# Forget gates in fp32 by four column tiles, and running sums by quarter, in a hybrid decoder layer

## The chip, the cores and the metric

The kernel runs on the 8 cores of one Trainium2 chip. Each core makes 128 of the 1,024 output rows; the cores do not talk to each other. The metric is the device time of the slowest core in microseconds (us). Before the change the median of 3 runs is 309.33 us (309.08 to 310.62).

On each core TensorE (PE in the rows, its weight load PEld), VectorE (DVE), ScalarE (ACT), GpSimd (POOL) and SyncE (SP) run queues of their own, which wait for one another by semaphores only.

## The reference

```python
hn = rmsnorm(h, mix_pre_norm)                  # 1024 x 1024
q, k, v, f_logit, g = split(hn @ w_in)         # 512, 512, 512, 8, 1024 columns
log_f = log_sigmoid(f_logit + b_forget)        # 1024 tokens x 8 heads
c = cumsum(log_f, axis=tokens)
s = (q @ k.T) / 8 + c[:, None] - c[None, :]    # per head, causal
att = softmax(s) @ v
gm = u * (tril(w_s) @ layernorm(vv) + b_s)     # u, vv = gelu(g)
h = h + rmsnorm([rmsnorm(att), rmsnorm(gm)] @ w_out)
h = h + rmsnorm((silu(a) * b) @ w_ffn_out)     # a, b = rmsnorm(h) @ w_ffn_in
h = h + sigmoid(rmsnorm(h) @ w_ple_gate) * rmsnorm(p @ w_ple)
```

A core needs keys, values and forget gates of all tokens up to its own 128, and everything else for its own 128 only. The tokens are rolled so that the own chunk is always the last of eight; a mask (`keep`, `penalty`) takes out the ones that lie after it.

## The kernel before

Weights come in units of 128 x 1,024 fp32 (512 KB). Each is split by ACT into a high part (L793, a copy to fp32r) and by DVE into a low part (L1087, or L401 on POOL for five units), and a product is three matmuls (L423 to L425: high by high, low by high, high by low). There are four places for split units (`w_split`), so the high part of unit n waits until PE has used unit n-4 (`unit_used`). `unit_ready` is PE's wait for the low part. Raw units wait in a ring of four places, and later in places that the inputs, keys and values leave free; SP loads them in one fixed order, each as soon as the unit before it in its place is split.

Every order below is written out by hand in the code.

- **Keys.** For each k of eight blocks of input rows, PE multiplies the input (`xs`) with the key weights into eight PSUM banks (four head pairs by two halves of the tokens). This runs in passes: banks 0 to 3 while the input arrives, then banks 4 and 5, then 6 and 7. One bank and one k is a key group of three matmuls.
- **Forget gates.** `forget(k)` is done between the groups of the first pass: four matmuls of 512 columns into banks 4 and 5, with a high and a low part of the eight weight columns side by side (`wf_split`, 40 columns). ACT takes the low rows out (L835), DVE adds them (L1126), and the second pass waits for that (`f_taken`), since it needs the banks.
- **Row scale.** `sum_by_token` adds squares by token (L484), ACT and DVE make the inverse root (`x_rstd`), `spread_rstd` makes it a row on all partitions (L492, fp32), and ACT copies it to `rstd_row` (L841). DVE then scales each key bank (`scale_keys`, L1138), ACT takes the high part of the scaled keys (`high_keys`, L849), and DVE the low part (`split_keys`, L1149). The value products come after the last key pass and need the low part of unit U_V, which on DVE stands behind the scales and splits of banks 0 to 5.
- **Running sums.** On 8 partitions by 1,024 tokens: logit (L1175), three ACT functions (L860 to L862), then min, scan and scale on DVE (L1181 to L1185). POOL stores the eight rows to DRAM (L367) and reads each back on 128 partitions (`bias`, 512 KB a head, L332); there are five places for eight rows.
- **Attention.** Own products for gMLP (`U_GV`), queries (`U_Q`) and gMLP (`U_GU`) follow the values, then the heads. For head n DVE adds `bias` to the scores and takes the least (L1226), ACT takes exp, PE turns the result (L606), ACT and DVE move it, PE multiplies with the values (L615). In DVE's queue the low parts of the output weights stand between the heads, and at n = 3 the product with `gain_mix` (L1257), which PE waits for at head 4 (L621). POOL issues, after five bias rows: `p_raw`, then it waits for the low part of the last unit that is loaded to an input place, then `gain_mix`, then the bias rows of heads 5 to 7.

## Time and profile before

| | us |
|---|---|
| median of 3 runs (lowest, highest) | 309.33 (309.08, 310.62) |
| profiled execution, device time | 309.42 |
| its span, slowest core (core 0) | 307.2 |
| spans of the others | 299.3 to 305.9 |
| PE busy | 283.9 (92%) |
| DVE busy | 221.1 (72%) |
| ACT busy | 201.1 (65%) |
| POOL busy | 38.8 (13%) |
| chain that ended last | PE 76%, DVE 9%, DMA 5%, ACT 4% |

The page is of the core with the longest span. The profiled execution lasted 2.2 us longer than that span (309.42 to 307.2). The page's 40 slices are of 7.7 us each: PE is at 9 tenths from the third slice on, but for slice 20 (3 tenths), slices 24 to 27 (4, 7, 8 and 8) and the last. The chain has one transfer in it that is not at the start: `bias<-c_scratch` with 3%.

### The profile page before, as it was taken

What the parts mean: (1) busy time and instruction counts of PE and PEld (TensorE: products, weight loads), DVE (VectorE), ACT (ScalarE), POOL (GpSimd) and SP (SyncE); (2) the same over time, 40 slices, a digit from 0 to 9 for tenths busy, and PEclk for the clock granted to TensorE, in tenths of its full rate; (3) what the DMA queues carried; (4) which work ended last, traced back from release to release, by engine and by line L of the source; (5) the groups of instructions that cost most, each with busy time, mean ns of one, the idle gap of its engine ahead of it and who ended that gap; (6) DMA issues with size and microseconds to landing.
All of it is one profiled execution on the core that took longest, in us unless ns stands there. A gap on an engine that the chain in (4) does not pass through costs nothing.

```text
span 307.2 us, 3854 instructions; the slowest of 8 cores (299.3 to 307.2 us)
## 1 busy us (share of the span) xinstructions
PE 283.9 (92%) x1427; PEld 231.0 (75%) x1427; DVE 221.1 (72%) x248; ACT 201.1 (65%) x265; POOL 38.8 (13%) x46
## 2 busy tenths in 40 slices
PE   6899999999999999999399947889999999999994
PEld 5577788888888888889299735568887888888674
DVE  0889519937530059884575798889998999998885
ACT  2968316644512589965273943798889888888892
POOL 3120200000040000004044093300000000000042
PEclk9799999999999999999779995999999999999999
DMA  6999400042159996106967999999999999999201
GB/s 156 325 307 340 152 2 0 1 138 87 52 147 231 287 284 235 70 0 106 264 247 243 291 301 349 330 354 343 332 314 327 337 356 336 326 316 367 119 1 68
DMA packets 24514, 67.89 MB, mean 221 GB/s; under 512 B 2232, under 2 KB 8376, under 8 KB 24496
## 3 DMA queue, kind: packets, MB, share of 16 engines
q1 hardware_dynamic: 21936, 59.29, 59.1%
q0 software_dynamic: 2272, 7.83, 9.2%
q10 hardware_dynamic: 288, 0.52, 0.7%
q8 instruction: 11, 0.18, 0.2%
q14 instruction: 7, 0.06, 0.1%
HBM read 67.08 MB, written 0.56 MB: 220 GB/s over the span
## 4 chain that ended last, share of the span: by engine, by line
PE 76%; DVE 9%; DMA 5%; ACT 4%; issue 3%; POOL 1%; DVEq 0%; ACTq 0%
PE ps L423 22%; PE ps L425 21%; PE ps L424 21%; DMA bias<-c_scratch 3%; PE ps L615 2%; DMA head<-x_head 2%; ACT w_split L793 2%; DVE y_both L1307 2%; DVE w_split L1087 2%; PE ps L606 1%; DVE y_both L1293 1%; PE ps L475 1%; PE ps L473 1%; DVE h L1320 1%; POOL w_split L401 1%
## 5 line engine op out<-in xcount | busy, mean ns | idle before, releaser
L1087 DVE TENSOR_TENSOR w_split<-raw_late,w_split 128x1024 fp32r<-128x1024 f32 x55 | 65.6, 1221 | 5.4 <-ACT w_split L793 3.2
L1087 DVE TENSOR_TENSOR w_split<-raw,w_split 128x1024 fp32r<-128x1024 f32 x37 | 46.9, 1279 | 30.7 <-ACT w_split L793 30.2
L793 ACT ACTIVATE w_split<-raw_late 128x1024 fp32r<-128x1024 f32 x60 | 62.3, 1058 | 4.1 <-PE ps L425 4.1
L793 ACT ACTIVATE w_split<-raw 128x1024 fp32r<-128x1024 f32 x37 | 38.9, 1058 | 24.0 <-PE ps L425 22.1
L423 PE MATMUL ps<-w_split,h_t 128*128 128x512 f32 (+1 forms) x112 | 44.5, 398 | 1.9 <-POOL w_split L401 1.2
L425 PE MATMUL ps<-w_split,h_t 128*128 128x512 f32 (+1 forms) x112 | 42.6, 381 | 0.0
L424 PE MATMUL ps<-w_split,h_t 128*128 128x512 f32 (+1 forms) x112 | 42.5, 379 | 0.0
L423 PE MATMUL ps<-w_split,xs 128*128 128x512 f32 x88 | 34.4, 390 | 0.0
L425 PE MATMUL ps<-w_split,xs 128*128 128x512 f32 x88 | 34.3, 389 | 0.0
L424 PE MATMUL ps<-w_split,xs 128*128 128x512 f32 x88 | 34.2, 389 | 0.0
L401 POOL TENSOR_TENSOR w_split<-raw_late,w_split 128x1024 fp32r<-128x1024 f32 x5 | 13.3, 2661 | 114.8 <-ACT w_split L793 114.8
L423 PEld LDWEIGHTS ps<-w_split,h_t 128*128 128x128 f32 x112 | 21.4, 191 | 7.9 <-issue 1.7
L423 PE MATMUL ps<-xs,w_split 128*128 128x512 f32 x62 | 25.0, 403 | 0.0
L424 PE MATMUL ps<-xs,w_split 128*128 128x512 f32 x62 | 24.7, 398 | 0.0
L425 PE MATMUL ps<-xs,w_split 128*128 128x512 f32 x62 | 24.6, 397 | 0.0
L425 PEld LDWEIGHTS ps<-w_split,h_t 128*128 128x128 f32 x112 | 21.4, 191 | 4.2
L424 PEld LDWEIGHTS ps<-w_split,h_t 128*128 128x128 f32 x112 | 21.4, 191 | 3.2
L425 PEld LDWEIGHTS ps<-w_split,xs 128*128 128x128 f32 x88 | 16.5, 188 | 3.5
L423 PEld LDWEIGHTS ps<-w_split,xs 128*128 128x128 f32 x88 | 16.5, 188 | 3.4
L424 PEld LDWEIGHTS ps<-w_split,xs 128*128 128x128 f32 x88 | 16.5, 188 | 3.3
L902 ACT ACTIVATE probs<-probs,neg_max 128x1024 f32<-128x1024 f32 x8 | 9.2, 1151 | 12.9 <-DVE neg_max L1226 12.9
L423 PE MATMUL ps<-w_split,hid_t 128*128 128x512 f32 x44 | 17.3, 394 | 0.0
(212 smaller groups left out, 506.9 us busy)
## 6 DMA issues: line engine op xcount, KB each, us to landing
raw_late<-weights SPq DMA_DIRECT2D x60, 512.0 KB, 12.5
raw<-weights SPq DMA_DIRECT2D x37, 512.0 KB, 11.1
bias<-c_scratch POOLq DMA_DIRECT2D x8, 512.0 KB, 13.1
raw_late<-x_t SPq DMA_DIRECT2D x7, 512.0 KB, 13.0
raw_x<-weights SPq DMA_DIRECT2D x6, 512.0 KB, 14.1
raw<-weights ACTq DMA_DIRECT2D x2, 256.0 KB, 6.8
ws<-ws_t POOLq DMA_DIRECT2D x1, 512.0 KB, 8.3
x_own<-x SPq DMA_DIRECT2D x1, 512.0 KB, 6.8
```

What stands on the lines that cost most here:

```text
L401: pool.tensor_tensor(w[:, 1, :], raw[RAW[AT["w", u]][0]], w[:, 0, :].bitcast(fp32), ALU.subtract).then_inc(pool_split, 1)
L423: nc.tensor.matmul(bank, a_high, b_high, start=first, stop=False)
L424: nc.tensor.matmul(bank, a_low, b_high, start=False, stop=False)
L425: return nc.tensor.matmul(bank, a_high, b_low, start=False, stop=last)
L473: nc.tensor.matmul(rows[0:LOW_AT + HEADS], wf_split[:, k, :], xs[:, tok, 0, k, :], start=k == 0, stop=False, skip_group_check=True)
L475: mm = nc.tensor.matmul(rows[0:HEADS], wf_split[:, k, 0:HEADS], xs[:, tok, 1, k, :], start=False, stop=k == KT - 1, skip_group_check=True)
L606: mm = nc.tensor.transpose(ps[:, 4 + half, kb % 4 * P:(kb % 4 + 1) * P], probs[hd % 3][:, kb * P:(kb + 1) * P], ident[:, :])
L615: mm = nc.tensor.matmul(ps[:, 6, ch], probs_t[hd % 2][:, kb, :], values_sb[:, kb, ch], start=kb == 0, stop=kb == CHUNKS - 1)
L793: ins = act.activation(as_slot(slot, w_split[n % SPLIT_SLOTS][:, 0, :]), raw[slot], ACT.Copy)
L902: act.activation(probs[hd % 3][:, :], probs[hd % 3][:, :], ACT.Exp, scale=-1.0, bias=neg_max[:, hd:hd + 1], accum_out=row_sum[:, hd:hd + 1 ...
L1087: ins = dve.tensor_tensor(as_slot(slot, w[:, 1, :]), raw[slot], as_slot(slot, w[:, 0, :].bitcast(fp32)), ALU.subtract)
L1307: dve.scalar_tensor_tensor(out=dst[:, quarter], in0=rows[:, quarter], scalar=scale[:, 0:1], in1=residual[:, quarter], op0=ALU.mult, op1=AL ...
```

## The change

- The forget gates are one fp32 product: weights times the pre-norm gain in 32 columns (`wf_gained`, made by POOL), raw input rows as the moving side, and for each k four matmuls of 256 columns, one for each quarter of the tokens, each at a column tile of its own (`tile_position=(0, 32 g)`), into bank 6. So head h of quarter g is partition 32 g + h.
- The logits, functions and running sums are on 128 partitions by 256 tokens. Sums start anew in each quarter; a 128 x 128 matrix (`earlier`) times the last column adds up the quarters before (`carry_sums`), between the first and the second unit of `U_GV`. DVE adds the carry behind the low parts of `U_GV`, and PE waits for the result (`c_ready`) ahead of `U_Q`.
- The key passes are banks 0 to 4, then 5, 7 and 6 one by one. The row scale is spread in two halves, both through bank 7, after k = 1 and k = 4 of the second pass.
- POOL issues all eight bias rows ahead of `gain_mix`. ACT waits for the stored sums ahead of the queries, not ahead of the values.

```diff
-K_PASSES = (range(0, 4), range(4, 6), range(6, 8))
-F_BANK, SUM_BANK = 4, 6
+K_ORDER = (0, 1, 2, 3, 4, 5, 7, 6)
+K_PASSES = ((0, 1, 2, 3, 4), (5,), (7,), (6,))
+F_BANK, SUM_AT, SPREAD_BANK = 6, 256, 7
+QUARTER, ROWS = TOKENS // 4, 32
 COLUMNS = KT + GROUPS
 SQUARES = 3
-LOW_AT = 32
...
-        return (t + 2) % 8
+        return (2, 3, 4, 5, 0, 1, 7, 6)[t]
...
+            pool.tensor_tensor(wf_gained[:, :, 0:HEADS], wf_raw, cols[:, 0:KT].unsqueeze(2).broadcast_to([P, KT, HEADS]),
+                               ALU.mult).then_inc(wf_ready, 1)
...
+            pool.wait_ge(x_summed, 1)
+            pool.dma_start(earlier[:, :], earlier_t).then_inc(earlier_in, 16)
+            pool.dma_start(keep[:, :], reach[0]).then_inc(keep_in, 16)
+            pool.dma_start(penalty[:, :], reach[1]).then_inc(penalty_in, 16)
             pool.wait_ge(c_ready, 1)
-            pool.dma_start(c_scratch, f_c[0:HEADS, :]).then_inc(c_stored, 16)
-            pool.wait_ge(c_stored, 16)
+            for g in range(4):
+                pool.dma_start(c_scratch[:, g * QUARTER:(g + 1) * QUARTER], f_c[ROWS * g:ROWS * g + HEADS, :]
+                               ).then_inc(c_stored, 16)
+            pool.wait_ge(c_stored, 64)
             pool.wait_ge(k_split, 16)
             for hd in range(HEADS):
                 if hd == len(bias):
 
                     pool.wait_ge(unit_used, V_DONE)
                     pool.dma_start(p_raw[:, :, :], p_t).then_inc(p_in, 16)
-
-                    pool.wait_ge(split_made, LAST_IN_X + 1)
-                    row(gain_mix, gains[G_MIX:G_MIX + 1, :], gain_mix_in)
                 if hd >= len(bias):
                     pool.wait_ge(scored, hd - len(bias) + 1)
                 row(bias[hd % len(bias)], c_scratch[hd:hd + 1, :], bias_in[hd % len(bias)])
+            pool.wait_ge(split_made, LAST_IN_X + 1)
+            row(gain_mix, gains[G_MIX:G_MIX + 1, :], gain_mix_in)
             row(gain_post, gains[G_POST:G_POST + 1, :], gain_post_in)
...
-                for c in range(2):
-                    tok = slice(4 * c, 4 * c + 4)
-                    rows = ps[:, F_BANK + c, :].rearrange("p (c t) -> p c t", c=4)
-                    nc.tensor.matmul(rows[0:LOW_AT + HEADS], wf_split[:, k, :], xs[:, tok, 0, k, :],
-                                     start=k == 0, stop=False, skip_group_check=True)
-                    mm = nc.tensor.matmul(rows[0:HEADS], wf_split[:, k, 0:HEADS], xs[:, tok, 1, k, :],
-                                          start=False, stop=k == KT - 1, skip_group_check=True)
-                if k == KT - 1:
-                    mm.then_inc(f_done, 1)
+                for g in range(4):
+                    if k == 0:
+                        tokens = first_tokens(g // 2)[:, g % 2 * QUARTER:(g % 2 + 1) * QUARTER]
+                    else:
+                        tokens = raw[RAW[AT["x", k]][0]][:, g * QUARTER:(g + 1) * QUARTER]
+                    mm = nc.tensor.matmul(ps[ROWS * g:ROWS * (g + 1), F_BANK, 0:QUARTER], wf_gained[:, k, :], tokens,
+                                          start=k == 0, stop=k == KT - 1, skip_group_check=True, tile_position=(0, ROWS * g))
+                if k == 0:
+                    mm.then_inc(first_forgot, 1)
...
-            def spread_rstd():
+            def spread_rstd(half):
 
                 pe.wait_ge(x_rstd_ready, 1)
-                for t in range(CHUNKS):
-                    mm = nc.tensor.matmul(ps[:, SUM_BANK + t // 4, t % 4 * P:(t % 4 + 1) * P],
+                if half == 1:
+                    pe.wait_ge(rstd_row_ready, 1)
+                for n in range(4):
+                    t = 4 * half + n
+                    mm = nc.tensor.matmul(ps[:, SPREAD_BANK, n * P:(n + 1) * P],
                                           x_rstd[:, t:t + 1].broadcast_to([P, P]), ident[:, :], start=True, stop=True)
                 mm.then_inc(rstd_spread, 1)
...
-                keys_of(k, unit_ready(U_K + k // 2), (1, 3) if k == 0 else K_PASSES[0])
-
-            pe.wait_ge(f_taken, 1)
+                keys_of(k, unit_ready(U_K + k // 2), (1, 3, 4) if k == 0 else K_PASSES[0])
+
             for k in range(KT):
                 keys_of(k, w_split[k // 2], K_PASSES[1])
-                if k == 0:
-                    spread_rstd()
-
-            pe.wait_ge(rstd_row_ready, 1)
+                if k == 1:
+                    spread_rstd(0)
+                if k == 4:
+                    spread_rstd(1)
+
+            pe.wait_ge(rstd_row_ready, 2)
             for k in range(KT):
-                mm = keys_of(k, w_split[k // 2], K_PASSES[2])
+                keys_of(k, w_split[k // 2], K_PASSES[2])
+
+            pe.wait_ge(f_scaled, 4)
+            for k in range(KT):
+                mm = keys_of(k, w_split[k // 2], K_PASSES[3])
...
+            def carry_sums(n):
+                if n != 0:
+                    return
+                pe.wait_ge(v_out, 2)
+                pe.wait_ge(earlier_in, 16)
+                pe.wait_ge(c_summed, 1)
+                nc.tensor.matmul(ps[:, 3, 0:1], earlier[:, :], f_c[:, QUARTER - 1:QUARTER], start=True, stop=True
+                                 ).then_inc(carried, 1)
+
             pe.wait_ge(v_out, 1)
-            local(U_GV, 4, 2, own)
+            local(U_GV, 4, 2, own, carry_sums)
+            pe.wait_ge(c_ready, 1)
             pe.wait_ge(v_out, 2)
             local(U_Q, 4, 3, own)
...
-            act.wait_ge(rstd_spread, 1)
-            act.activation(rstd_row[:, :].rearrange("p (b c) -> p b c", b=2), ps[:, SUM_BANK:SUM_BANK + 2, :], ACT.Copy
-                           ).then_inc(rstd_row_ready, 1)
+            for half in range(2):
+                act.wait_ge(rstd_spread, half + 1)
+                act.activation(rstd_row[:, half * BANK:(half + 1) * BANK], ps[:, SPREAD_BANK, :], ACT.Copy
+                               ).then_inc(rstd_row_ready, 1)
...
-            for b in range(6):
+            for b in K_ORDER[:7]:
                 high_keys(b)
             high_units(U_V + 2)
-            high_keys(6)
-            high_keys(7)
+            high_keys(K_ORDER[7])
             high_units(U_V + 4)
...
-            act.wait_ge(c_stored, 16)
...
+            act.wait_ge(c_stored, 64)
...
-            dve.wait_ge(f_low_made, 1)
-            dve.tensor_tensor(f_z[0:HEADS, :].rearrange("p (b c) -> p b c", b=2), ps[0:HEADS, F_BANK:F_BANK + 2, :],
-                              f_low[0:HEADS, :].rearrange("p (b c) -> p b c", b=2), ALU.add).then_inc(f_taken, 1)
...
+            def scale_forgets(g):
+                rows = slice(ROWS * g, ROWS * (g + 1))
+                dve.tensor_tensor(f_z[rows, :], ps[rows, F_BANK, 0:QUARTER], rstd_row[rows, g * QUARTER:(g + 1) * QUARTER],
+                                  ALU.mult).then_inc(f_scaled, 1)
 
             dve.wait_ge(rstd_row_ready, 1)
             scale_keys(0)
-            dve.wait_ge(f_taken, 1)
-            dve.tensor_tensor(f_z[0:HEADS, :], f_z[0:HEADS, :], rstd_row[0:HEADS, :], ALU.mult).then_inc(f_scaled, 1)
-            for b in range(1, 4):
-                scale_keys(b)
-                split_keys(b - 1)
+            dve.wait_ge(rstd_row_ready, 2)
+            for g in range(4):
+                scale_forgets(g)
+            for n in range(1, 4):
+                scale_keys(n)
+                split_keys(n - 1)
             split_keys(3)
-
             scale_keys(4)
+            split_keys(4)
             scale_keys(5)
-            split_keys(4)
             split_keys(5)
+            scale_keys(7)
+            split_keys(7)
             low_units(U_V + 2)
             scale_keys(6)
-            scale_keys(7)
             low_units(U_V + 3)
             split_keys(6)
-            split_keys(7)
-
-            z, ln, c_row = f_z[0:HEADS, :], f_ln[0:HEADS, :], f_c[0:HEADS, :]
-            dve.wait_ge(f_scaled, 1)
+
+            dve.wait_ge(f_scaled, 4)
             dve.wait_ge(bf_in, 16)
-            dve.tensor_scalar(z, z, bf_col[0:HEADS, 0:1], None, ALU.add).then_inc(f_logit, 1)
+            dve.tensor_scalar(f_z[:, :], f_z[:, :], bf_col[:, 0:1], None, ALU.add).then_inc(f_logit, 1)
             low_units(U_V + 4)
 
 
             dve.wait_ge(f_ln_ready, 1)
             dve.wait_ge(f_logit, 1)
-            step(dve.scalar_tensor_tensor(out=ln, in0=z, scalar=0.0, in1=ln, op0=ALU.min, op1=ALU.subtract))
+            step(dve.scalar_tensor_tensor(out=f_ln[:, :], in0=f_z[:, :], scalar=0.0, in1=f_ln[:, :], op0=ALU.min,
+                                          op1=ALU.subtract))
             dve.wait_ge(keep_in, 16)
-            step(dve.tensor_tensor_scan(c_row, keep[0:HEADS, :], ln, 0.0, ALU.mult, ALU.add))
+            dve.tensor_tensor_scan(f_c[:, :], keep[:, :], f_ln[:, :], 0.0, ALU.mult, ALU.add).then_inc(c_summed, 1)
+
+            low_units(U_GV + 4)
+            dve.wait_ge(carried, 1)
+            step(dve.tensor_copy(carry[:, :], ps[:, 3, 0:1]))
+            step(dve.tensor_scalar(f_c[:, :], f_c[:, :], carry[:, 0:1], -float(HEAD_DIM) ** 0.5, ALU.add, ALU.mult))
             dve.wait_ge(penalty_in, 16)
-            dve.scalar_tensor_tensor(out=c_row, in0=c_row, scalar=-float(HEAD_DIM) ** 0.5, in1=penalty[0:HEADS, :],
-                                     op0=ALU.mult, op1=ALU.add).then_inc(c_ready, 1)
+            dve.tensor_tensor(f_c[:, :], f_c[:, :], penalty[:, :], ALU.add).then_inc(c_ready, 1)
```

DVE in the key stage of the kernel before, from the scale of bank 4 on (`k_raw` are scaled keys, `w_split_49` and `w_split_50` the first two value units):

```order
L1138 TENSOR_TENSOR k_raw_122<-ps,rstd_row 128x512 [waits k_split,k_high,k_done]
L1138 TENSOR_TENSOR k_raw_123<-ps,rstd_row 128x512 [waits k_split,k_high,k_done]
L1149 TENSOR_TENSOR keys_73<-k_raw_122,keys_73 64x512 [waits k_high,k_scaled]
L1149 TENSOR_TENSOR keys_74<-k_raw_122,keys_74 64x512 [waits k_high]
L1149 TENSOR_TENSOR keys_73<-k_raw_123,keys_73 64x512 [waits k_high,k_scaled]
L1149 TENSOR_TENSOR keys_74<-k_raw_123,keys_74 64x512 [waits k_high]
L1087 TENSOR_TENSOR w_split_49<-raw_53,w_split_49 128x1024 [waits high_made]
L1087 TENSOR_TENSOR w_split_50<-raw_54,w_split_50 128x1024 [waits high_made]
L1138 TENSOR_TENSOR k_raw_124<-ps,rstd_row 128x512 [waits k_split,k_high,k_done]
L1138 TENSOR_TENSOR k_raw_125<-ps,rstd_row 128x512 [waits k_split,k_high,unit_used]
```

and of the changed kernel, from the same place:

```order
L1157 TENSOR_TENSOR k_raw_124<-ps,rstd_row 128x512 [waits k_split,k_high,k_done]
L1169 TENSOR_TENSOR keys_73<-k_raw_124,keys_73 64x512 [waits k_high,k_scaled]
L1169 TENSOR_TENSOR keys_74<-k_raw_124,keys_74 64x512 [waits k_high]
L1157 TENSOR_TENSOR k_raw_125<-ps,rstd_row 128x512 [waits k_split,k_high,k_done]
L1169 TENSOR_TENSOR keys_73<-k_raw_125,keys_73 64x512 [waits k_high,k_scaled]
L1169 TENSOR_TENSOR keys_74<-k_raw_125,keys_74 64x512 [waits k_high]
L1157 TENSOR_TENSOR k_raw_126<-ps,rstd_row 128x512 [waits k_split,k_high,k_done]
L1169 TENSOR_TENSOR keys_75<-k_raw_126,keys_75 64x512 [waits k_high,k_scaled]
L1169 TENSOR_TENSOR keys_76<-k_raw_126,keys_76 64x512 [waits k_high]
L1109 TENSOR_TENSOR w_split_49<-raw_53,w_split_49 128x1024 [waits high_made]
L1109 TENSOR_TENSOR w_split_50<-raw_54,w_split_50 128x1024 [waits high_made]
L1157 TENSOR_TENSOR k_raw_127<-ps,rstd_row 128x512 [waits k_split,k_high,unit_used]
```

Ahead of the low part of the first value unit there now stand three scales and six splits in the order scale, split, split, where there were two scales and four splits.

PE in the second key pass of the kernel before (L492 spreads the row scale, L423 to L425 are a key group), from bank 5 at k = 0 on:

```order
L423 MATMUL ps<-xs,w_split_49 128x512
L424 MATMUL ps<-xs,w_split_49 128x512
L425 MATMUL ps<-xs,w_split_49 128x512
L492 MATMUL ps<-ident,x_rstd 128x128 [waits x_rstd_ready]
L492 MATMUL ps<-ident,x_rstd 128x128 x7
L423 MATMUL ps<-xs,w_split_49 128x512
L424 MATMUL ps<-xs,w_split_49 128x512
L425 MATMUL ps<-xs,w_split_49 128x512
```

and of the changed kernel, from k = 1 of its second pass:

```order
L430 MATMUL ps<-xs,w_split_49 128x512
L431 MATMUL ps<-xs,w_split_49 128x512
L432 MATMUL ps<-xs,w_split_49 128x512
L502 MATMUL ps<-ident,x_rstd 128x128 [waits x_rstd_ready]
L502 MATMUL ps<-ident,x_rstd 128x128 x3
L430 MATMUL ps<-xs,w_split_50 128x512
L431 MATMUL ps<-xs,w_split_50 128x512
L432 MATMUL ps<-xs,w_split_50 128x512
```

The first half of the spread now stands after two key groups of the second pass, where the whole stood after two. Behind it the changed kernel has 6 + 8 + 8 = 22 key groups and the second half of the spread; the kernel before had 14 + 16 = 30 groups.

POOL of the kernel before, from the last of the first five bias rows on:

```order
L332 DMA bias_95<-c_scratch 128x1024
L374 DMA p_raw<-p_t 128x256 [waits unit_used]
L332 DMA gain_mix<-gains 128x1024 [waits split_made]
L332 DMA bias_91<-c_scratch 128x1024 [waits scored]
L332 DMA bias_92<-c_scratch 128x1024 [waits scored]
L332 DMA bias_93<-c_scratch 128x1024 [waits scored]
```

and of the changed kernel, from the same row:

```order
L335 DMA bias_98<-c_scratch 128x1024
L382 DMA p_raw<-p_t 128x256 [waits unit_used]
L335 DMA bias_94<-c_scratch 128x1024 [waits scored]
L335 DMA bias_95<-c_scratch 128x1024 [waits scored]
L335 DMA bias_96<-c_scratch 128x1024 [waits scored]
L335 DMA gain_mix<-gains 128x1024 [waits split_made]
```

`gain_mix` stood ahead of the last three bias rows and now stands behind them.

## Rows read from the trace of the kernel before

**Rows 1.** Cores view: span and mean granted TensorE clock of each core.

```profile
core 0: 307.2 us, clock 0.972
core 1: 300.0 us, clock 0.988
```

**Rows 2.** Windows of core 0: stretch, its length, each engine busy (instructions), granted clock, DMA share, GB/s.

```profile
150.00:162.00 12.00, 9.75 (x61) 8.94 (x62) 10.10 (x13) 8.50 (x14) 3.81 (x2) 0.72 0.67 236
...
152.25:156.95 4.70, 4.70 (x20) 4.02 (x20) 2.90 (x5) 3.25 (x6) 0.00 (x0) 0.52 1.02 413
```

**Rows 3.** Timeline of core 0 around the gap: start, length, instruction, count [idle before and releaser].

```profile
138.16 0.53 POOL L332 DMA_DIRECT2D gain_mix<-gains  x1 [28.28 <-DVE w_split L1087]
...
138.68 1.57 POOL L332 DMA_DIRECT2D bias<-c_scratch  x3
...
145.04 1.89 PE L615 MATMUL ps<-values_sb,probs_t 128*128 128x64 f32 x16
149.22 1.22 DVE L1226 CUSTOM_DVE_ANT_0 probs<-ps,bias 128x1024 f32<-128x1024 f32 x1 [7.88 <-DMA bias<-c_scratch]
...
152.25 1.11 PE L621 MATMUL ps<-ident,gv 128*128 128x128 f32 x4 [5.32 <-DVE gv L1257]
```

**Rows 4.** DMA view, single issues: KB each, us to landing.

```profile
gain_mix<-gains POOLq DMA_DIRECT2D x1, 512.0 KB, 6.2
...
bias<-c_scratch POOLq DMA_DIRECT2D x1, 512.0 KB, 10.5
...
c_scratch<-f_c POOLq DMA_DIRECT2D x1, 32.0 KB, 2.1
```

**Rows 5.** Timeline of core 1, the same gap.

```profile
147.12 0.66 PE L621 MATMUL ps<-ident,gv 128*128 128x128 f32 x4 [1.80 <-DVE gv L1257]
```

**Rows 6.** Timeline of core 0, PE: one set of forget products, then four key groups.

```profile
28.00 0.40 PE L473 MATMUL ps<-xs,wf_split 128*40 128x512 f32 x1
...
28.94 0.40 PE L423 MATMUL ps<-xs,w_split 128*128 128x512 f32 x1
...
31.69 0.40 PE L473 MATMUL ps<-xs,wf_split 128*40 128x512 f32 x1
```

**Rows 7.** Timeline of core 0, PE: the fp32 products that spread the row scale.

```profile
43.13 1.95 PE L492 MATMUL ps<-ident,x_rstd 128*128 128x128 f32 x16
44.84 0.48 PE L423 MATMUL ps<-xs,w_split 128*128 128x512 f32 x1
```

**Rows 8.** Timeline of core 0, ACT in the key stage.

```profile
45.12 1.03 ACT L841 ACTIVATE rstd_row<-ps 128x1024 f32<-128x1024 f32 x1 [5.76 <-PE ps L492]
...
52.94 1.29 ACT L849 ACTIVATE keys<-k_raw 64x512 fp32r<-64x512 f32 x2 [0.87 <-DVE k_raw L1138]
...
59.16 2.02 ACT L793 ACTIVATE w_split<-raw 128x1024 fp32r<-128x1024 f32 x2
```

**Rows 9.** Timeline of core 0, DVE in the key stage.

```profile
47.92 0.67 DVE L1138 TENSOR_TENSOR k_raw<-ps,rstd_row 128x512 f32<-128x512 f32 x1
...
55.80 1.29 DVE L1138 TENSOR_TENSOR k_raw<-ps,rstd_row 128x512 f32<-128x512 f32 x2
57.26 2.84 DVE L1149 TENSOR_TENSOR keys<-k_raw,keys 64x512 fp32r<-64x512 f32 x4 [0.17 <-ACT keys L849]
60.25 2.36 DVE L1087 TENSOR_TENSOR w_split<-raw,w_split 128x1024 fp32r<-128x1024 f32 x2
```

**Rows 10.** Timeline of core 0, PE: the first value product.

```profile
65.35 0.39 PE L423 MATMUL ps<-w_split,xs 128*128 128x512 f32 x1
```

**Rows 11.** Timeline of core 0 from the end of the values to the first score.

```profile
109.33 0.54 POOL L374 DMA_DIRECT2D p_raw<-p_t  x1 [19.17 <-PE ps L425]
...
119.95 1.12 ACT L882 ACTIVATE q_rows<-ps,x_rstd 128x1024 f32<-128x1024 f32 x1 [0.29 <-PE ps L425]
...
110.17 1.23 DVE L1087 TENSOR_TENSOR w_split<-raw,w_split 128x1024 fp32r<-128x1024 f32 x1 [9.65 <-ACT w_split L793]
...
127.50 1.22 DVE L1226 CUSTOM_DVE_ANT_0 probs<-ps,bias 128x1024 f32<-128x1024 f32 x1
```

90 lines of the change are left out of this document (46 added, 44 removed).

## The prediction

> **What bounds the kernel now.** I read the cores first: core 0 needs 307.2 us, core 1 needs 300.0 [rows 1], so two cores that run one program are 7 us apart. Then the page's 40 slices: PE is at 9 tenths from the third slice to the one that ends at 146 us and again in the feed-forward part, with the stretch between them thinner. The windows show that stretch: from 150 to 162 us PE is busy for 9.75 of 12 us at a granted clock of 0.72 [rows 2]. The timeline shows what lies there. On core 0 PE stands for 5.32 us in front of L621, which needs `gv` from DVE; DVE had waited 7.88 us for a bias row, and that row was issued at 138.68, since POOL came to it only at 138.16, behind `gain_mix` [rows 3]. It took 10.5 us to land, `gain_mix` 6.2 [rows 4]. On core 1 PE's wait is 1.80 us [rows 5]. So up to 145 us PE is the bound, then the late bias row is, and behind it PE, DVE and the weight stream in turn.
>
> **The forget gates on PE.** Before, one set of four matmuls takes 28.94 - 28.00 = 0.94 us, and a key group (31.69 - 28.94) / 4 = 0.687 us [rows 6]. Eight sets are 7.5 us, all on PE's full stretch. Now a set is four fp32 products of 256 columns. An fp32 product is two instructions; sixteen of 128 columns took 44.84 - 43.13 = 1.71 us [rows 7], 0.107 us each, so 0.214 for 256 columns. No row has matmuls in column tiles. If all eight instructions of a set follow one another, a set is 1.71 us and eight are 13.7: 6.2 us more than before. If the four tiles run side by side, a set is 0.43 us and eight are 3.4: 4.1 us less. I take what lies between: the two instructions of a tile one after the other, the second beside the first of the next tile, five steps of 0.214, 1.07 us a set and 8.6 in all, **+1.1 us**. The rows favour neither end, since the serial one is all they show but none of them had a chance to overlap.
>
> The Trainium skill (TensorE: Matmul & The Clock Gate, Part 3 on packing small matmuls) says that matmuls in different column groups run at the same time, and has 2.38 times for three tiles. No run here shows it yet; scaled to four tiles (3.2 times) it would make a set 0.54 us, an estimate from that page, and the term -3.2.
>
> **The key stage.** PE's key work is the same 64 groups, but how much of it is left behind the row scale is not. Before, the spread ended at 44.84 and the first value product ran at 65.35 [rows 7, 10]: 30 groups. DVE went through its scales and splits without a real gap and finished the low parts of the first two value units at 62.6 [rows 9], 2.7 us ahead of PE; the first of them was ready at 61.4. Now let zero be the end of the first half of the spread.
> - PE: 22 groups by 0.687 and half a spread (0.86) bring it to the values at **16.0**.
> - DVE has bank 0 early, but the four forget scales need the second half of the row: three groups (2.06), half a spread (0.86), 0.28 to ACT's start (45.12 behind 44.84 [rows 7, 8]), about 0.6 for half of its 1.03 copy: 3.8. Four scales of 256 columns: 1,024 columns take 1.2 (half of 2.36) and 512 take 0.67 [rows 9], so about 0.43 each: 5.5.
> - Banks 1 to 3 are scaled and 0 to 3 split as before, which ran from 47.92 to 55.80 [rows 9], 7.9 us: 13.4.
> - Banks 4 and 5: now each split comes right behind its scale, so DVE waits for ACT's first copy (half of 1.29 [rows 8]). Scale 0.67, copy 0.65, about 0.1 of signals, split 1.42 (half of 2.84 [rows 9]): 2.85 each, 19.1.
> - Bank 7 is scaled at 19.8. ACT copies it (1.29), then takes the high part of the first value unit, which now stands behind bank 7's keys (1.0, half of 2.02 [rows 8]): 22.2. Low part on DVE (1.2, half of 2.36 [rows 9]): **23.4**.
>
> PE wants that unit at 16.0 and gets it at 23.4: a new wait of **7.4 us** ahead of the values. It does not depend on the forget gates, which lie ahead of zero. Queued behind it on PE is everything else; nothing that PE waits for later comes sooner for it, so it moves the end one for one. A wait of 5.32 us is followed by a granted clock of 0.52 over 4.70 us of full work [rows 2, 3], which is 4.70 x 0.48 = 2.3 us of lost work. Behind 7.4 us I take **2.1 us**. The bounds: no loss as on core 1, whose wait was 1.80 [rows 5], and 2.3. The wait itself I bound by 5.5 (if signals and copies overlap better) and 8.5.
>
> **Removed from ACT and DVE.** The copy of the low rows, their sum and the wide work on 8 partitions lie beside PE's full stretch: nothing. The spread is later by the groups that stand ahead of it, and PE had the scale in hand long before.
>
> **The running sums.** Let E be the end of the values, 109.33 [rows 11]. The carry product runs behind the first gMLP unit (two groups, 1.37) at E + 1.6. DVE's low part at 110.17 [rows 11] ends at E + 2.1; a copy of one column and two passes of 256 columns (0.43 each) end at E + 3.2. PE asks for it at E + 5.7, so no wait. DVE is full from there to the first score at 127.50 [rows 11] but for 0.3 us gaps, so its 1.1 us of new work comes out as some **0.5 us** there. The four stores leave POOL until E + 5.4 and land 2.1 us (as now) to 6.2 us (as `gain_mix`, the shortest of the large ones) later [rows 4]: E + 7 to E + 11, against ACT's need at 119.95, E + 10.6 [rows 11]. The first bias row then lands 6.2 to 10.5 us on [rows 4], E + 14 to E + 21, against E + 18.2. These are close; I take no wait of size, and keep 4 us as the other end.
>
> **The bias rows first.** Rows 5 to 7 are now issued when scores 0 to 2 are done, near 129 to 134 in the old time, instead of 138.68. The 5.32 us of PE's wait go, and with them the 2.3 us of slow clock: **-7.6 us on core 0**. What is late next is `gain_mix`, which leaves at the same time as before (138.16, since it waits for the same low part) and lands at 144.4 if the rows ahead of it are through. DVE would reach the product with it near 144 and PE L621 at 146.9 (145.04 and 1.89 [rows 3]). If the queue is still full, DVE waits: I take 0.5 us, of 0 to 4. On core 1 only its 1.80 us go.
>
> **The sum**, against the profiled execution (309.42, 2.2 above its span). Core 0: 307.2 + 1.1 + 7.4 + 2.1 + 0.5 - 7.6 + 0.5 = 311.2. Core 1: 300.0 + 1.1 + 9.5 + 1.0 - 1.8 = 309.8. The slowest is core 0, with 2.2 around it 313.4, 4.0 more than 309.42. On the median of 309.33: **313.3 us**.
>
> **The rivals.**
> - *The four tiles run one after the other*, and the rest is as above. For it: every fp32 row here is serial. Against: nothing in the trace. Five more us: 318.4. Chance 0.22.
> - *The four tiles run side by side*: a set is four products on four parts of the array, each with 32 weight columns. 5.2 us less: 308.1, no difference that can be measured. It is the case of the Trainium skill's page TensorEngine Tiling (Array Packing), Key Properties: different tiles execute in parallel, though a change of mode drains the array. With that page's drain, twice a set, it ends somewhat above. Chance 0.20.
> - *No wait at the values.* The key stage keeps up, since DVE had 2.7 us of slack there and starts on bank 0 before the pass ends. Then the bias rows decide, and it is faster: 313.3 - 9.5 = 303.8. Against: DVE's own busy time from bank 0 on is 7 scales, 7 pairs of splits and the forget scales, 7 x 0.67 + 7 x 1.42 + 1.7 = 16.3 us, alone more than PE's 16.0. It decides from a wait under 3 us on. Chance 0.13.
> - *The bias rows come late.* Sums that are ready at E + 3, behind the values instead of in the middle of them, leave nine rows of 512 KB one behind the other in POOL's queue; at some 3 us a row the ninth, `gain_mix`, lands near E + 40 while PE asks at E + 37.5. 3 us more: 316.3. Chance 0.07.
> - The forecast itself: 0.38, with a range of its own from 311 to 316.
>
> A difference under 0.5% (1.5 us) is not told apart from none here. Faster: 0.10 of the case without a wait (serial tiles would eat the rest) and 0.07 of the tiles side by side: 0.17. Same: the other 0.13 of the tiles side by side and 0.04 from the lower edge of the rest: 0.17. Slower: 0.66. The range goes from 306.5 (tiles side by side with a shorter wait) to 319 (serial tiles), and leaves out most of the case without a wait and a little above.
>
> **What would show it.** In the changed profile: a PE gap of about 7 us ahead of the first value product, released by DVE's low part, and a granted clock near 0.5 behind it; sets of forget products of 1.07 us (0.43 or 1.71 for the rivals); no wait on `bias` near head 5, L621 without a gap, and cores 0 and 1 within 2 us of each other. It is wrong if the value products start on time, or if the gap is there and the end does not move by it.

## The result, and the profile after

The changed kernel takes 312.23 us in the median of 5 runs (311.44 to 346.81), the kernel before 309.35 us beside it (309.08 to 310.62). The ratio is 1.0074, with a 95% interval from 1.0045 to 1.0102: slower by 0.7%. The run of 346.81 us had one half of the chip at a lower clock, as runs of some versions below had too; ratios and their intervals leave such runs out, while this median, and that of the version with the bias rows last again, hold one each.

The profiled execution took 311.44 us. Its cores view (span, mean granted clock) answers to [rows 1]:

```profile
core 0: 307.4 us, clock 0.972
core 1: 307.4 us, clock 0.977
...
core 6: 309.7 us, clock 0.967
```

The eight cores, which were 7.9 us apart before (299.3 to 307.2), now lie within 3.1 (306.6 to 309.7). The page, which shows core 6, has one new wait in its group of value products (busy, mean ns, then idle time before it and what ended it):

```profile
L430 PE MATMUL ps<-w_split,xs 128*128 128x512 f32 x88 | 35.7, 405 | 8.0 <-DVE w_split L1109 8.0
```

The timeline of core 0 shows what stands ahead of it on DVE, then PE's first value product:

```profile
58.85 0.69 DVE L1157 TENSOR_TENSOR k_raw<-ps,rstd_row 128x512 f32<-128x512 f32 x1
60.31 1.40 DVE L1169 TENSOR_TENSOR keys<-k_raw,keys 64x512 fp32r<-64x512 f32 x2 [0.77 <-ACT keys L872]
61.75 0.69 DVE L1157 TENSOR_TENSOR k_raw<-ps,rstd_row 128x512 f32<-128x512 f32 x1
63.62 1.41 DVE L1169 TENSOR_TENSOR keys<-k_raw,keys 64x512 fp32r<-64x512 f32 x2 [1.18 <-ACT keys L872]
65.05 0.69 DVE L1157 TENSOR_TENSOR k_raw<-ps,rstd_row 128x512 f32<-128x512 f32 x1
66.51 1.40 DVE L1169 TENSOR_TENSOR keys<-k_raw,keys 64x512 fp32r<-64x512 f32 x2 [0.76 <-ACT keys L872]
68.17 2.36 DVE L1109 TENSOR_TENSOR w_split<-raw,w_split 128x1024 fp32r<-128x1024 f32 x2 [0.26 <-ACT w_split L819]
...
69.45 0.80 PE L430 MATMUL ps<-w_split,xs 128*128 128x512 f32 x1 [8.02 <-DVE w_split L1109]
```

Each of banks 4, 5 and 7 is scaled, DVE stands until ACT has copied it, and then splits it. PE is done with the keys at 61.4, and the first value unit's low part comes behind all three banks, at 69.4. The windows of core 0 (stretch, length, each engine busy, granted clock, DMA share, GB/s) show the second cost:

```profile
69.45:75.60 6.15, 6.15 (x15) 4.81 (x16) 3.66 (x5) 3.26 (x4) 0.00 (x0) 0.50 0.55 175
75.60:78.00 2.40, 2.40 (x12) 2.00 (x11) 2.11 (x3) 1.34 (x2) 0.00 (x0) 0.99 0.63 218
```

Behind the wait PE is busy all the time at a granted clock of 0.50, the level of 1.2 GHz: 6.15 us that do 3.1 us of work.

The other gap is gone. On core 0, in place of the 5.32 us of [rows 3]:

```profile
124.89 2.63 POOL L335 DMA_DIRECT2D bias<-c_scratch  x5 [3.18 <-DMA c_scratch<-f_c]
...
141.27 0.53 POOL L335 DMA_DIRECT2D bias<-c_scratch  x1 [3.25 <-DVE neg_max L1255]
...
145.47 0.53 POOL L335 DMA_DIRECT2D gain_mix<-gains  x1 [3.68 <-DVE w_split L1109]
...
151.67 0.69 DVE L1286 TENSOR_TENSOR gv<-gm,gain_mix 128x512 f32<-128x512 f32 x1
...
154.08 0.61 PE L647 MATMUL ps<-ident,gv 128*128 128x128 f32 x4
```

Neither DVE nor PE has a wait in its brackets there. The ninth row, `gain_mix`, leaves last and is in time, though with little to spare: it takes 6.1 us to land, until 151.6, and on core 6 DVE waits 0.27 us for it, which PE does not feel.

Cut at marks on PE, the profiled executions compare so (us; mean of the 8 cores, and core 0 in brackets; "bias only" and "low first" are two experiments of below, which ran beside each other on one chip):

| stretch on PE | before | after | bias only | low first |
|---|---|---|---|---|
| start to first key product (L423, now L430) | 7.8 (8.4) | 7.8 (7.2) | 8.1 | 7.9 |
| to the first product of the spread | 34.5 (34.7) | 37.7 (37.3) | 34.7 | 38.0 |
| to the first value product | 22.22 (22.22) | 25.00 (25.00) | 22.22 | 16.81 |
| to the first score | 60.8 (60.8) | 63.4 (64.0) | 60.76 | 61.0 |
| to the last product with `values_sb` | 38.0 (41.0) | 33.3 (33.3) | 33.3 | 33.3 |
| to the last matmul | 135.8 (136.1) | 136.0 (136.1) | 136.3 | 136.1 |

On the mean core the change costs 4.2 us: +3.3, +2.8, +2.6, -4.7 and +0.2. Part of it does not reach the time, since the bias rows had held up core 0 (41.0 in their stretch) more than core 1 (35.6), and the slowest core counts.

### The profile page after: what moved, and what is told of

The parts are those of the page before. It is cut to its first block, busy times and chain, and to the rows that moved or that the text cites. A ratio compares the mean times of both kernels' runs of the same rounds, so it can differ in the third digit from the quotient of the medians.

```text
span 309.7 us, 3934 instructions; the slowest of 8 cores (306.6 to 309.7 us)
## 1 busy us (share of the span) xinstructions
PE 282.8 (91%) x1461; PEld 229.0 (74%) x1461; DVE 215.9 (70%) x252; ACT 197.3 (64%) x264; POOL 40.4 (13%) x50
## 4 chain that ended last, share of the span: by engine, by line
PE 76%; DVE 12%; ACT 5%; issue 2%; DMA 2%; POOL 1%; DVEq 0%; ACTq 0%
PE ps L430 21%; PE ps L432 20%; PE ps L431 20%; PE ps L641 4%; DVE keys L1169 3%; PE ps L632 2%; ACT w_split L819 2%; DMA head<-x_head 2%; DVE y_both L1336 2%; PE ps L482 1%; DVE k_raw L1157 1%; DVE y_both L1322 1%; PE ps L620 1%; PE ps L616 1%; DVE w_split L1109 1%
## 5 line engine op out<-in xcount | busy, mean ns | idle before, releaser
L1109 DVE TENSOR_TENSOR w_split<-raw,w_split 128x1024 fp32r<-128x1024 f32 x37 | 45.7, 1246 | 38.7 <-ACT w_split L819 38.4
L819 ACT ACTIVATE w_split<-raw_late 128x1024 fp32r<-128x1024 f32 x60 | 62.2, 1056 | 4.2 <-PE ps L432 4.1
L430 PE MATMUL ps<-w_split,h_t 128*128 128x512 f32 (+1 forms) x112 | 44.7, 399 | 1.9 <-POOL w_split L408 1.2
L430 PE MATMUL ps<-w_split,xs 128*128 128x512 f32 x88 | 35.7, 405 | 8.0 <-DVE w_split L1109 8.0
L432 PE MATMUL ps<-w_split,xs 128*128 128x512 f32 x88 | 35.2, 400 | 0.0
L431 PE MATMUL ps<-w_split,xs 128*128 128x512 f32 x88 | 35.2, 400 | 0.0
L430 PEld LDWEIGHTS ps<-w_split,h_t 128*128 128x128 f32 x112 | 21.5, 192 | 7.7 <-DVE w_split L1109 1.5
L430 PEld LDWEIGHTS ps<-w_split,xs 128*128 128x128 f32 x88 | 17.2, 196 | 12.0 <-DVE w_split L1109 8.5
L430 PE MATMUL ps<-xs,w_split 128*128 128x512 f32 x62 | 25.5, 411 | 0.0
L431 PEld LDWEIGHTS ps<-w_split,xs 128*128 128x128 f32 x88 | 17.2, 196 | 3.5
L432 PEld LDWEIGHTS ps<-w_split,xs 128*128 128x128 f32 x88 | 17.1, 194 | 3.7
L430 PE MATMUL ps<-w_split,hid_t 128*128 128x512 f32 x44 | 17.3, 394 | 0.0
L872 ACT ACTIVATE keys<-k_raw 64x512 fp32r<-64x512 f32 x16 | 10.1, 629 | 11.4 <-DVE k_raw L1157 11.2
```

Of the source, the lines that this page charges most:

```text
L430: nc.tensor.matmul(bank, a_high, b_high, start=first, stop=False)
L431: nc.tensor.matmul(bank, a_low, b_high, start=False, stop=False)
L432: return nc.tensor.matmul(bank, a_high, b_low, start=False, stop=last)
L819: ins = act.activation(as_slot(slot, w_split[n % SPLIT_SLOTS][:, 0, :]), raw[slot], ACT.Copy)
L872: act.activation(keys[2 * pair + a][rows, c * BANK:(c + 1) * BANK], k_raw[n % 4][rows, :], ACT.Copy).then_inc(k_high, 1)
L1109: ins = dve.tensor_tensor(as_slot(slot, w[:, 1, :]), raw[slot], as_slot(slot, w[:, 0, :].bitcast(fp32)), ALU.subtract)
```

## Experiments

The runs of the experiments come from three chips, on which the kernel before took 309.9 us (the first run of the low part first, the first one of the bias rows, the bias rows last again, and 72 matmuls), 310.6 us (140 matmuls, bank 7, one column tile, the first run of two sets) and 310.6 us (the second runs). So versions are compared by their ratios to the kernel before on the same chip.

### The low part of the first value unit first

The edit to the changed kernel, on DVE, and on ACT the high part of that unit ahead of banks 4, 5 and 7:

```diff
             split_keys(3)
+            low_units(U_V + 1)
             scale_keys(4)
-            split_keys(4)
             scale_keys(5)
-            split_keys(5)
+            split_keys(4)
             scale_keys(7)
-            split_keys(7)
-            low_units(U_V + 2)
+            split_keys(5)
             scale_keys(6)
+            low_units(U_V + 2)
+            split_keys(7)
```

Expected:

> The changed kernel with one move: DVE and ACT make the low and high part of the first value unit right behind the splits of key bank 3, and the scales of banks 4, 5, 7 and 6 come ahead of most of their splits. Theory Q (the 8.0 us wait of PE ahead of the values is only the place of that low part in DVE's queue, and it moves the end one for one with the slow clock behind it): the wait falls under 1 us, no half clock near 65 to 75 us, and the time falls by 8.0 and the 1.9 to 3.1 us of lost work, to 300.5 to 303. Rival R (DVE has too much work between the row scale and the values, so the wait only goes elsewhere, to the key banks that the value products take over, or to the second value unit): PE waits 4 us or more somewhere between 60 and 90 us, and the time is 306 or more.

and in a second run beside the bias edit alone (next section):

> The changed kernel with the low part of the first value unit ahead of the last key banks on the vector engine. Theory (a forget set is 0.765 us in place of 0.91, eight of them -1.2 us; the carry costs +0.25 us): 1 to 2.5 us under the bias edit alone, 300.5 to 302.5 us. Rival (the column tiles save nothing that reaches the end, since the start of the kernel waits for the token blocks anyway): the two are equal within 0.3%.

Measured: ratio 0.974 [0.9699, 0.9781] to the kernel before at first; the four runs that it rests on took 300.5 to 303.73 us. The second time 301.05 us (300.66 to 301.15), ratio 0.9699 [0.9667, 0.9731]. Core 0 of the second, first the timeline of DVE and PE, then one window:

```profile
61.01 1.23 DVE L1113 TENSOR_TENSOR w_split<-raw,w_split 128x1024 fp32r<-128x1024 f32 x1
62.15 1.28 DVE L1161 TENSOR_TENSOR k_raw<-ps,rstd_row 128x512 f32<-128x512 f32 x2
...
63.42 0.39 PE L430 MATMUL ps<-w_split,xs 128*128 128x512 f32 x1
```

```profile
65.00:75.00 10.00, 10.00 (x46) 8.28 (x45) 9.35 (x13) 7.37 (x10) 0.00 (x0) 1.00 0.37 111
```

The low part ends at 62.2, the value products start at 63.42 with no wait, and PE stays at full clock. From spread to values it takes 16.81 us: the 22 key groups by 0.687 and the spread of 1.71 make 16.82 [rows 6, 7]. So the wait was a matter of order on DVE, and of the order on ACT that feeds it, and not of too much work. Wait and clock together (8.2 and 2.4 us in the means of the table) are nearly all of what separates 312 from 301. This version beats both kernels.

### The bias rows first, alone

The kernel before, with one edit on POOL:

```diff
                     pool.dma_start(p_raw[:, :, :], p_t).then_inc(p_in, 16)
-
-                    pool.wait_ge(split_made, LAST_IN_X + 1)
-                    row(gain_mix, gains[G_MIX:G_MIX + 1, :], gain_mix_in)
                 if hd >= len(bias):
                     pool.wait_ge(scored, hd - len(bias) + 1)
                 row(bias[hd % len(bias)], c_scratch[hd:hd + 1, :], bias_in[hd % len(bias)])
+            pool.wait_ge(split_made, LAST_IN_X + 1)
+            row(gain_mix, gains[G_MIX:G_MIX + 1, :], gain_mix_in)
```

Expected, at first and again beside the version above:

> The kernel before with the last part of the change alone: the bias rows of heads 5 to 7 are issued ahead of gain_mix. Theory Q: PE's wait at L621 goes on every core; the cores that waited 5.3 us and had 6.8 us of half clock (0, 2, 5, 6) gain 6 to 7.6 us, the others 2, so all spans lie between 298 and 301 and the time is 300.5 to 303.5. Rival R (gain_mix behind three more rows comes late and DVE waits for it instead): a wait of 2 to 5 us at the product with gain_mix, time 305 to 309.

> The kernel before with one edit, gain_mix behind the last three bias rows, beside the two kernels with everything else on the same chip. In one earlier undisturbed run it took 303.0 us. Theory (nearly all the gain of the best version is this one edit): 302 to 304.5 us, 2.0 to 2.4% under the kernel before. Rival (that single run was a lucky one, and without the column tiles cores still differ): 305 to 307 us.

Measured: the first time only one run could be compared, 303.04 us, and the question stayed open. The second time it was 303.55 us (303.23 to 303.87), ratio 0.9782 [0.975, 0.9815]. The stretch from the first score to the last product with `values_sb` is 33.3 us on all eight cores, and on core 0:

```profile
147.54 0.61 PE L620 MATMUL ps<-ident,gv 128*128 128x128 f32 x4
```

without a wait. So this edit alone is worth 2.2%, and everything else in the version with the low part first adds 2.5 us (303.55 to 301.05). In the table's means that is 2.1 us less up to the first value product (38.0 + 16.8 against 34.7 + 22.2) and 0.2 more up to the first score.

### The bias rows last again

The changed kernel with the same edit undone, `gain_mix` again ahead of the last three bias rows.

> The changed kernel with that part undone: gain_mix again ahead of the bias rows of heads 5 to 7. Theory Q (the part is worth the same here): PE waits 2 to 5 us at the turn of gv again, with a half clock behind it on some cores, and the time is 3 to 8 us above the changed kernel, 315 to 320. Rival R (the queue is emptier in the changed kernel, where a bias row lands in 7.1 us and not 13.1, so the order hardly matters): within 1.5 us of the changed kernel, 311 to 314.

Measured: 319.48 us, ratio 1.0309 [1.0285, 1.0334], against 1.0074 for the changed kernel: 2.35%, or 7.3 us. Core 2:

```profile
148.61 0.53 POOL L335 DMA_DIRECT2D gain_mix<-gains  x1 [17.09 <-DVE w_split L1110]
...
149.12 1.57 POOL L335 DMA_DIRECT2D bias<-c_scratch  x3
...
159.62 1.22 DVE L1256 CUSTOM_DVE_ANT_0 probs<-ps,bias 128x1024 f32<-128x1024 f32 x1 [7.83 <-DMA bias<-c_scratch]
...
162.65 1.11 PE L648 MATMUL ps<-ident,gv 128*128 128x128 f32 x4 [5.27 <-DVE gv L1287]
```

POOL stands for 17.09 us in front of `gain_mix` with three rows queued behind it whose places are long free, and the gap of [rows 3] is back. The order on POOL is the cause in both kernels, whatever the sums do.

### Matmuls that keep PE at work

72, and then 140, matmuls that no one reads, between the last key product and the values (the edit with 140 differs in that number only):

```diff
+            pe.wait_ge(k_scaled, 3)
+            warm(72, 2)
```

> The changed kernel with 72 small matmuls (128 x 128, bf16) in a bank that is free, put on PE ahead of its wait for the first value unit, so that PE is busy through most of the 8.0 us. They add work of some 7.2 us that fits in the wait. Theory Q (half clock behind the wait costs 1.9 to 3.1 us by core): the granted clock stays at 1.0, the value products start when they did, and the time falls by 2 to 3 us, to 309 to 310.5. Rival R (the clock falls all the same, or the slow stretch was covered): no change, 312.

> The changed kernel with 140 matmuls that no one reads between the last key product and the wait before the values, so that TensorE works through nearly all of the wait of 8.0 us (72 of them filled about 4 us of it, and 6.8 us at half clock stayed behind it). Theory (half of full clock behind the wait comes from the idle time and takes 1.9 to 3.1 us of the values): the wait is under 1 us, no half clock between 65 and 80 us, the time 309 to 310.5 us. Rival (the half clock there is part of the chip's own throttling, or the warm products delay the vector engine's work): 311.5 to 313 us.

Core 0 with 72, the timeline and a window, then the same with 140:

```profile
61.39 4.19 PE L465 MATMUL ps<-ident_bf 128*128 128x128 bf16 x72
69.57 0.80 PE L430 MATMUL ps<-w_split,xs 128*128 128x512 f32 x1 [3.99 <-DVE w_split L1111]
```

```profile
69.57:75.50 5.93, 5.93 (x16) 4.71 (x17) 3.47 (x4) 3.26 (x4) 0.00 (x0) 0.58 0.52 178
```

```profile
61.84 7.99 PE L465 MATMUL ps<-ident_bf 128*128 128x128 bf16 x140
...
70.02 0.50 PE L430 MATMUL ps<-w_split,xs 128*128 128x512 f32 x1 [0.19 <-DVE w_split L1111]
```

```profile
65.00:75.00 10.00, 9.81 (x109) 8.77 (x107) 6.47 (x8) 6.48 (x8) 0.00 (x0) 1.00 0.33 92
```

72 of them filled only 4.19 us; behind the 3.99 us that remained the clock was 0.58. The comparable runs took 311.7 and 312.0 us, and the ratio, 1.0065 [1.0031, 1.0098], is not told from the changed kernel's. That run decides nothing. With 140 the value products start as late as before, but at a clock of 1.00: from them to the first score it is 61.2 us in the mean and not 63.4, and the time is 309.96 us, ratio 0.9977 [0.9959, 0.9995], 1.0% under the changed kernel's. With the start of the values unchanged, this isolates the price of the clock: 2.2 us of PE's time in the trace, and 3.0 us of the run by the ratios, whose intervals leave some 2 to 4 us.

### Bank 7 behind the low part

A smaller step in the same order, on DVE and, for the high part, on ACT:

```diff
             split_keys(5)
+            low_units(U_V + 1)
             scale_keys(7)
             split_keys(7)
```

> The changed kernel with one step of the vector engine moved: the scale and split of bank 7 go behind the low part of the first value unit, which the first value product waits for; on the scalar engine the high part of that unit goes ahead of bank 7's. Theory (the wait of 8.0 us before the values is the vector engine's own queue: bank 7 is 0.77 + 1.45 + 1.45 us ahead of the low unit): the wait falls to about 4.5 to 5.5 us, the stretch of half clock behind it is no longer than before, and the time is 307.5 to 310 us. Rival (what ends the wait is the last key bank's products, whatever the vector engine does first): wait 8 us and 312 us.

Measured: 309.52 us, ratio 0.9971 [0.9953, 0.999]. Core 0:

```profile
66.57 0.80 PE L430 MATMUL ps<-w_split,xs 128*128 128x512 f32 x1 [4.90 <-DVE w_split L1111]
```

Spread to values falls by 3.1 us (25.00 to 21.88), the wait by 3.1, and the ratio by 1.03%, 3.2 us, or 2.1 to 4.2 with the intervals: one for one within them. From values to first score it is still 63.4 us in the mean. A wait of 4.9 us costs as much clock as one of 8.0, and so did the 3.99 us that the 72 matmuls left (63.6 us from values to first score).

### All forget products of a set in one column tile

Behind the first of the eight sets all four products go to the same 32 partitions. This leaves three quarters' gates without those parts, so its output is not that of the reference; what PE is given to do is the same:

```diff
+                    at = ROWS * g if k == 0 else 0
-                    mm = nc.tensor.matmul(ps[ROWS * g:ROWS * (g + 1), F_BANK, 0:QUARTER], wf_gained[:, k, :], tokens,
-                                          start=k == 0, stop=k == KT - 1, skip_group_check=True, tile_position=(0, ROWS * g))
+                    mm = nc.tensor.matmul(ps[at:at + ROWS, F_BANK, 0:QUARTER], wf_gained[:, k, :], tokens,
+                                          start=k == 0, stop=k == KT - 1, skip_group_check=True, tile_position=(0, at))
```

> The changed kernel, but for token quarters' sets behind the first (k > 0) all four forget products go to column tile 0 and partitions 0 to 31, so the gates of three quarters are left out; the work issued is the same. What one set costs side by side and one after another is measured by this. If the four tiles overlap (in the changed kernel's trace eight instructions lie in 22.58 to 23.15, 0.66 us to the next key product), one tile makes a set one after another: eight instructions of about 0.21 us, 1.7 to 1.9 us a set, seven sets: +7 to +9 us ahead of the values' wait; DVE ends bank 7 no later, so of this the wait of 8.0 us before the values takes most only if DVE is not pushed by the key banks: DVE waits for the first banks, so both sides move together and the time is 318 to 321 us. If the short set were only a matter of how the records are drawn, the set would take the same 0.66 us and the time stays 312 us.

Measured: 320.26 us, ratio 1.0317 [1.0302, 1.0331], 2.4% over the changed kernel's. Forget sets in the timelines, two single ones and then the last two (a double set), which stand back to back ahead of the sum over tokens (`sum_squares`), with the key products on either side of them. The changed kernel, core 1, and last the first half of its spread, eight instructions:

```profile
25.43 0.64 PE L482 MATMUL ps<-raw_late,wf_gained 128*32 128x256 f32 x8
29.63 0.64 PE L482 MATMUL ps<-raw_late,wf_gained 128*32 128x256 f32 x8
...
37.71 0.39 PE L432 MATMUL ps<-xs,w_split 128*128 128x512 f32 x1
38.03 1.07 PE L482 MATMUL ps<-raw_late,wf_gained 128*32 128x256 f32 x16
39.03 1.95 PE L491 MATMUL ps<-ones,sum_squares 128*128 128x1 f32 x16
40.84 0.48 PE L430 MATMUL ps<-xs,w_split 128*128 128x512 f32 x1
...
45.72 1.05 PE L502 MATMUL ps<-ident,x_rstd 128*128 128x128 f32 x8
46.53 0.48 PE L430 MATMUL ps<-xs,w_split 128*128 128x512 f32 x1
```

All in one tile, core 6:

```profile
26.88 1.91 PE L483 MATMUL ps<-raw_late,wf_gained 128*32 128x256 f32 x8
32.35 1.91 PE L483 MATMUL ps<-raw_late,wf_gained 128*32 128x256 f32 x8
34.19 0.50 PE L430 MATMUL ps<-xs,w_split 128*128 128x512 f32 x1
...
43.28 3.64 PE L483 MATMUL ps<-raw_late,wf_gained 128*32 128x256 f32 x16
46.85 1.95 PE L492 MATMUL ps<-ones,sum_squares 128*128 128x1 f32 x16
```

The kernel before, core 1 (first rows of two sets, the key product ahead of the double set, the first rows of its two sets, the sum and the next key product):

```profile
22.73 0.40 PE L473 MATMUL ps<-xs,wf_split 128*40 128x512 f32 x1
...
26.40 0.40 PE L473 MATMUL ps<-xs,wf_split 128*40 128x512 f32 x1
...
33.54 0.39 PE L425 MATMUL ps<-xs,w_split 128*128 128x512 f32 x1
33.76 0.39 PE L473 MATMUL ps<-xs,wf_split 128*40 128x512 f32 x1
...
34.68 0.39 PE L473 MATMUL ps<-xs,wf_split 128*40 128x512 f32 x1
...
35.60 1.84 PE L484 MATMUL ps<-ones,sum_squares 128*128 128x1 f32 x16
37.30 0.49 PE L423 MATMUL ps<-xs,w_split 128*128 128x512 f32 x1
```

From one single set to the next there are four key groups before and five in the others, of 0.687 us each [rows 6]. What is left is the set: 3.67 - 2.75 = 0.92 us before, 4.20 - 3.435 = 0.765 with four tiles, 5.47 - 3.435 = 2.03 in one tile. The double set, from its own start to that of the sum, goes from 1.84 us before to 1.00, and in one tile 3.57: the same sixteen instructions are 3.6 times as fast on four tiles as on one. That leaves out what it costs to go in and out. From the key product ahead of the double set to the first one behind the sum it is 3.76 us before and 3.13 with four tiles, 0.63 less.

### Two sets at a time

The version with the low part first, and its eight sets in four pairs:

```diff
                 if k == 0:
                     first_keys()
-                else:
+                elif k % 2 == 0:
+                    forget(k - 2)
                     forget(k - 1)
```

> The kernel with the low unit first (300.5 to 303.7 us) and the forget sets done two at a time, so that TensorE goes from whole array to column tiles and back four times in place of seven or eight. If a set of 0.66 us is 0.43 us of products and 0.23 us of going in and out, a pair takes 1.1 us in place of 1.32 and the key passes end 0.7 to 0.9 us sooner: 299.5 to 302.5 us. If the 0.23 us is paid for each tile's first instruction, a pair takes 1.3 us and the time is unchanged at 300.5 to 303.7 us.

> The same with the forget sets two at a time. Theory (a pair takes 1.20 us in place of 2 x 0.765 from one key product to the next, four pairs -1.3 us, of which the key pass that waits for its blocks hides some): 0.4 to 1.3 us under the kernel with single sets. Rival (hidden wholly by that wait): equal.

Core 6 of the first run:

```profile
23.53 1.07 PE L482 MATMUL ps<-raw_late,wf_gained 128*32 128x256 f32 x16
...
31.60 1.07 PE L482 MATMUL ps<-raw_late,wf_gained 128*32 128x256 f32 x16
```

From pair to pair there are ten key groups, 6.87 us, so a pair is 8.07 - 6.87 = 1.20 us against 2 x 0.765 = 1.53. The second set of a pair costs 0.435, which is two steps of the 0.214 us that the prediction took for one fp32 instruction of 256 columns; what is left of a single set, 0.33 us, is paid once for each block of sets, however many are in it. It is the same in one tile: there a second set adds 3.57 - 1.84 = 1.73 us (1.84 from 32.35 to 34.19 above), which leaves 0.30 of the 2.03. And fp32 products on the whole array show no such price: eight instructions of the spread take 0.81 us (45.72 to 46.53 above), sixteen 1.71 [rows 7]. Nor do narrow weights by themselves: the four matmuls of a set before, with weights of 40 and 8 columns, take the 0.23 us each that a key product takes. So what is left as its cause is going from the whole array to column tiles and back. The last two sets stood together already, so three such changes go and not the four that the second expectation counts: 1.0 us less, of which the stretch from first key product to spread shows 0.7 (38.0 to 37.3). The times are 300.92 us (ratio 0.969 [0.9675, 0.9706]) and, on one chip with single sets, 300.51 us (0.9687 [0.965, 0.9723]) against 301.05. The traces show the step; the times don't tell it apart.

## Why the prediction was right or wrong

The time, 312.23, lies in the range, and 1.1 us under the forecast of 313.3, on the side that I held likeliest, slower. One step of it failed by its size, and others made up for a part. In marks on PE, what the prediction said of core 0 and what that core did:

| stretch | predicted | core 0 | mean core |
|---|---|---|---|
| start to first key product | 0 | -1.3 | 0.0 |
| to the spread (8 more groups 5.5, forgets +1.1) | +6.6 | +2.6 | +3.3 |
| to the values (16.0 + 0.86 + 7.4 - 22.2) | +2.0 | +2.8 | +2.8 |
| to the first score (clock 2.1, carry 0.5) | +2.6 | +3.2 | +2.6 |
| to the last value product (-7.6 + 0.5) | -7.1 | -7.7 | -4.7 |
| rest | 0 | 0.0 | +0.2 |

**The forget gates: the step that failed.** I took "five steps of 0.214, 1.07 us a set and 8.6 in all, +1.1 us", between serial and side by side, since no row favoured an end. The traces show them side by side: six single sets of 0.765 in place of 0.92 us (-0.9) and the double one, with the sum behind it, 0.63 us shorter (-0.6), -1.6 us in all. The term was 2.7 us off and had the wrong sign. The rival with the tiles side by side had the mechanism, and its 0.43 us is what a second set costs, but a single set also pays 0.33 us for the change of tiling, which its 308.1 left out. The serial rival, given 0.22, is what one tile does: 2.03 us a set, more than the 1.71 that I had as the upper end. The Trainium skill (TensorEngine Tiling (Array Packing), Key Properties) says that different tiles execute in parallel and that a change of mode drains the array; the traces agree with both, with 0.435 us for a second set and 0.33 us for the change. The Trainium skill (TensorE: Matmul & The Clock Gate, Part 3) has 2.38 times for three tiles; here four tiles give 3.6 times for a double set, and 2.03 / 0.765 = 2.7 for a single one. The 0.54 us a set that I estimated from it lies 0.2 under the 0.765 of the trace.

The mean shift to the spread is +3.3 us, where 5.5 - 1.6 = 3.9 would follow, and the 0.6 us between them are not explained. In both kernels PE stands 0.2 to 2.1 us in its first pass for weights and inputs that are not split yet, and begins it anywhere from 6.5 to 9.0 us; no run here takes that apart.

**The new wait** was right in place, releaser and size: 8.0 us for 7.4, on all cores. Each split came right behind its scale and DVE stood 0.77, 1.18 and 0.76 us for ACT's copy, where I had counted 0.75 each for banks 4 and 5. That it moves the end one for one is shown by the step with bank 7 (3.1 us of wait, 3.2 of time within 2.1 to 4.2) and by the low part first. The rival without a wait (0.13) is refuted for this order, though it describes the version that was made from it: it gave 303.8 where the runs have 301.

**The clock** took 3.0 us from core 0 (64.0 - 61.0) and 2.4 from the mean core (63.4 - 61.0), for 2.1 predicted. The filled wait shows that it is the idle time that costs it.

**The carry**: values to first score is 61.0 us with it and 60.76 without, 0.25 us for 0.5. No run changes the carry alone.

**The bias rows** gave 7.7 us on core 0, and I had 7.6. `gain_mix` costs PE nothing, for the 0.5 I took; the rival of late bias rows (0.07) did not come.

**Core 6.** I summed cores 0 and 1, and took the slower one. Core 0 ended at 307.4, 3.8 below my 311.2, of which the forgets are 2.7 and its earlier first key product 1.3, with 0.5 us more behind the last matmul against them. The slowest is core 6, 2.3 above core 0. Its window early on, and then that of core 0:

```profile
9.00:13.00 4.00, 3.87 (x11) 2.84 (x10) 2.23 (x4) 2.48 (x5) 0.00 (x0) 0.57 0.90 305
```

```profile
9.00:13.00 4.00, 3.83 (x22) 2.63 (x22) 1.67 (x3) 3.60 (x5) 0.00 (x0) 1.00 0.99 353
```

Half the instructions in the same time: 3.87 busy us at 0.57 lose up to 1.7 us. How much of it reaches the end is not shown: core 6 also began its keys 1.4 us later than core 0 (8.6 against 7.2) and took 1.2 us more to the spread (38.5 against 37.3), but in the kernel before core 0, at 0.62 in this window, was as fast to the spread as core 1 at 1.00 (34.7 and 34.9). Between one and four cores start so in the profiles of both kernels and of all experiments but the first bias run, and which ones changes from one execution to the next. So the sum of one core was 3.8 us too high and the step to the slowest core, which I had not made at all, 2.3 us too low: the time came out close by two errors of opposite sign.

## What to carry to other kernels

Where a prefetch or preparation for the next stage stands in an engine's queue behind the end of this stage, count it against the other engine's arrival, since the order of a few operations on DVE decided here over 8 us of wait and another 2 to 3 us of slow clock behind it. An issue queue that stands at a wait (here 17 us for `gain_mix`) holds back everything behind it, so sort it by when each item can go; that one edit gave 2.2%. And gather small products in column tiles next to each other, since it is entering and leaving the tiling that costs, 0.33 us each time in these traces, though three times of it could not be told apart in the kernel's time.
